# Constant products in four waits of TensorE between the router and the experts

**Profile.** The page is one execution under the profiler, slowest core; times in us unless marked ns, Lnnn a source line. Parts: engine busy times, 40 slices in busy tenths (PEclk is TensorE's granted clock), DMA queues, the critical chain, the costliest instruction groups (busy, mean ns, idle before and its releaser), DMA issues. The chain is left out here.

```text
span 2934.3 us, 31641 instructions
## 1 busy us (share of the span) xinstructions
PE 2765.0 (94%) x11363; PEld 1624.6 (55%) x11363; DVE 1839.1 (63%) x2654; ACT 764.5 (26%) x1656; POOL 1320.3 (45%) x1135
## 2 busy tenths in 40 slices
PE   7998999999999999999959996798898999999999
PEld 4554554444444444444534442467447888886885
DVE  3655886546677777565655432646558778776784
ACT  2213854611233333400221112512122111111002
POOL 1212884000277777810022001754219999995440
PEclk9999999999999999999969998799999999999999
DMA  7001331100200000020167896301211223227332
GB/s 291 22 0 50 88 101 61 72 1 0 86 1 1 1 1 1 1 73 7 72 230 312 355 386 230 123 0 58 100 72 51 80 101 108 88 82 290 119 134 81
DMA packets 151803, 288.30 MB, mean 98 GB/s; under 512 B 26680, under 2 KB 82656, under 8 KB 141792
## 3 DMA queue, kind: packets, MB, share of 16 engines
q1 hardware_dynamic: 141120, 256.71, 24.4%
q0 software_dynamic: 5760, 16.78, 1.9%
q10 hardware_dynamic: 4768, 12.79, 1.1%
HBM read 262.39 MB, written 50.08 MB: 106 GB/s over the span
## 5 line engine op out<-in xcount | busy, mean ns | idle before, releaser
L1828 POOL TENSOR_TENSOR arena_b<-arena_b 128x512 f32<-128x512 f32 x234 | 292.8, 1289 | 214.7 <-ACT arena_b L1804 214.7
L1836 DVE TENSOR_REDUCE arena_d<-ps 128x1 f32<-128x512 f32 (+1 forms) x384 | 212.2, 596 | 145.7 <-PE ps L1705 142.9
L1804 ACT ACTIVATE arena_b<-ps 128x512 f32<-128x512 f32 x266 | 144.3, 594 | 159.8 <-PE ps L1742 159.8
L1705 PE MATMUL ps<-arena_d,arena_a 64*128 64x512 f32 (+1 forms) x768 | 169.8, 523 | 0.1
L1443 PE MATMUL ps<-ring,arena_b 128*128 128x512 f32 (+1 forms) x384 | 169.1, 588 | 0.0
L1736 PE MATMUL ps<-arena_a,arena_d 64*128 64x512 f32 x640 | 168.5, 600 | 0.0
L2578 PE MATMUL ps<-ring,arena_a 128*128 128x512 f32 (+1 forms) x352 | 143.9, 602 | 3.4 <-ACT arena_a L2626 3.4
L1755 PE MATMUL ps<-arena_b,arena_d 128*64 128x512 f32 x532 | 123.2, 595 | 0.0
L4371 DVE TENSOR_TENSOR arena_d<-arena_d,arena_t 128x1024 f32<-128x1024 f32 x66 | 116.0, 1758 | 6.0
L1443 PEld LDWEIGHTS ps<-ring,arena_b 128*128 128x128 f32 x384 | 70.2, 190 | 83.7 <-issue 83.3
L1983 PE MATMUL ps<-ring,arena_c 128*128 128x512 f32 x256 | 112.2, 601 | 0.0
(11 more groups left out here) (759 smaller groups left out, 6389.6 us busy)
## 6 DMA issues: line engine op xcount, KB each, us to landing
ring<-in_w_gate SPq DMA_DIRECT2D x33, 1024.0 KB, 5.5
ring<-in_w_up SPq DMA_DIRECT2D x33, 1024.0 KB, 8.0
ring<-in_w_down SPq DMA_DIRECT2D x24, 1024.0 KB, 10.2
ring<-in_w_in SPq DMA_DIRECT2D x10, 2048.0 KB, 11.5
ring<-in_w_mod SPq DMA_DIRECT2D x32, 512.0 KB, 3.8
x_dram<-arena_b SPq DMA_DIRECT2D x24, 512.0 KB, 2.7
yslots<-arena_a ACTq DMA_DIRECT2D x24, 512.0 KB, 4.9
arena_a<-hl_dram SPq DMA_DIRECT2D x11, 1024.0 KB, 6.2
```

The lines of the kernel that those rows point to most:

```text
L1705: eng.matmul(ps[:, shared("s", u), 0:k1 - k0], qT[rows, pr, q0:q0 + P], kT[rows, pr // 2, k0:k1], start=True, stop=True).then_inc(s_S, 1)
L1804: eng.activation(prT[n % NPR], ps[:, shared("c", n), :], ACT.Exp).then_inc(s_ex, 1)
L1828: eng.tensor_tensor(acc, first, prT[n % NPR], ALU.add).then_inc(s_pa, 1)
L1836: eng.tensor_reduce(mx3[j % 2][:, t, e, piece:piece + 1], ps[:, shared("s", u), 0:k1 - k0], AX.X, ALU.max).then_inc(s_mx, 1)
```

**Timings so far.**

| what | value |
|---|---|
| median of 3 runs | 2935.27 us |
| the profiled execution's own time | 2936.25 us |
| its span in the trace | 2934.3 us |
| TensorE matmul busy (PE) | 2765.0 us, 94% |
| weight load busy (PEld) | 1624.6 us, 55% |
| VectorE busy (DVE) | 1839.1 us, 63% |
| ScalarE busy (ACT) | 764.5 us, 26% |
| GpSimd busy (POOL) | 1320.3 us, 45% |
| mean granted TensorE clock | 0.973 of full speed |

**Computes.**

```python
def hier_moe(h, p):                                  # t: 1024 tokens x 1024
    g_prob = softmax(t @ p['w_rg'] + p['b_rg'])      # 4 groups, top 1
    e_logits = (t @ p['w_re'] + p['b_re'])           # 16 experts in 4 groups
    # of the chosen group: softmax, top 2, weights that sum to 1
    combine = ...                                    # tokens x 16 weights, 2 of them not zero
    gate = einsum('td,edf->tef', t, p['w_gate'])     # w_gate, w_up: 16 x 1024 x 256
    up = einsum('td,edf->tef', t, p['w_up'])
    hid = silu(gate) * up * combine[..., None]
    return einsum('tef,efd->td', hid, p['w_down'])   # w_down: 16 x 256 x 1024
```

**Modification.** A helper issues `n` products of the identity with four copies of the identity side by side (128x128 times 128x512, float32) into one bank of the accumulator memory. It is called ahead of four waits of TensorE, with 8, 14, 13 and 21 products. The first call has a wait of its own, for the last sum that reads bank 0. In program order the calls come as 8, 14, 21 and 13.

```diff
+        def pe_repeated(eng, bank, n):
+            for _ in range(n):
+                eng.matmul(ps[:, bank, :], ident[:, :], bc(ident[:, :], 1, 4), start=True, stop=True)
+
         def pe_row(eng, piece, i):
...
                     if r >= 2:
                         pe_logits(eng, r - 2)
+            eng.wait_ge(s_wot, out_made(("p4", 3)))
+            pe_repeated(eng, 0, 8)
             pe_turn_tile(eng, LT - 1, x1[:, LT - 1, :], lambda t: eng.wait_ge(s_l1, N_L1 * (t + 1)), 0)
             pe_logits(eng, LT - 2)
             pe_logits(eng, LT - 1)
...
         def pe_router(eng):
+            pe_repeated(eng, 0, 14)
             eng.wait_ge(s_rt, 2)
...
         def pe_slot_weights(eng):
+            pe_repeated(eng, 3, 13)
             eng.wait_ge(s_place, N_WT)
...
         def pe_inverse(eng):
+            pe_repeated(eng, 0, 21)
             for j in range(2):
                 eng.wait_ge(s_place, N_ROWS - 1 + j)
```

**Predicted.** TensorE's start on the 290 us of expert slots was taken to set the end. Blocks outlasting their waits, less the higher clock's return, summed to about 8.5 us late, or some 2 more: 2944.5 us, range 2939 to 2949.

**Effect.** The kernel needs nearly the same time, 0.21% more.

| | before | with the change |
|---|---|---|
| median of 14 runs | 2935.64 us | 2942.45 us |
| lowest and highest | 2931.75 to 2940.0 us | 2938.32 to 2944.53 us |
| the profiled execution's own time | 2936.25 us | 2940.61 us |
| its span | 2934.3 us | 2938.7 us |
| mean granted TensorE clock | 0.973 | 0.981 |

The ratio is 1.0021 with a 95% interval of 1.0013 to 1.0029: slower by about 6 us, at a higher mean clock.

A forecast was written before the change was run, and what follows sets the result against it.

The forecast's parts named there:

- the step that decided the sign: In the four filled waits: a float32 product is two instructions, 0.88 us at full clock, so blocks overrun by some 22 us.
- At one instruction, 0.44 us: Alternative case for the four blocks: they last 3.5, 6.2, 9.2 and 5.7 us, inside their waits; time 2928 us.
- the first block paying for itself: At the last tile's turn and logits: these shrink from 8.6 to about 4.8 us, ending about 1 us ahead.
- the 9 and the 12.5: Predicted lateness: the third block holds the inverse back to about 9 us late, the fourth the slot weights to about 12.5.
- its sum 8.5 us: Total predicted over all four blocks and slot 0: about 8.5 us late, with nothing behind taking that up.
- 12.5 less 0.9 and 2.4: Slot weights about 12.5 us late; slot 0's turn gives back 0.9 and its gate and up product 2.4.
- slower by over 0.2%: Predicted outcome for the whole kernel time, chance 0.82, against 0.10 within 0.2% and 0.08 faster by over 0.2%.
- up to 2 us more: Allowance of some 2 us if the clock falls during the narrow logit products and the second block begins at half speed.
- the added instructions cost by their number: Rival for the 112 added instructions: half-wide products would take as long, time near 2942 us; no chance given.
- an earlier start of the experts would be lost later: Rival behind the blocks: gain lost to weight loads, half the products taking 2935.6 us or above; no chance given.
- loads or VectorE's chain set the pace: Rival on lateness before the first expert: twice the products would be partly hidden, staying under 2970 us; no chance given.
- the 7 to 8 us: Gain expected from half the products, their blocks nearly fitting the waits: about 2928 us against the kernel before.

**Why the prediction was right.**

**The main cause.** The change is slower because its blocks of products outlast the waits that they were put into; the first pays for that by the higher clock, the other three do not. A 128x512 product in float32 is two TensorE instructions of 0.43 us, 0.86 us in all (42 instructions from 1491.20 to 1509.23 us for 21 products). The 8, 14, 21 and 13 products took 7.1, 12.3, 18.2 and 11.4 us in waits that had been 4.0, 6.8, 9.5 and 6.4 us. With about half the products (4, 7, 11 and 7) the kernel took 2931.17 us, where 19 runs of the kernel before on the same chip had a median of 2937.35 us, and was faster, ratio 0.9982 (0.9973 to 0.9992). With the full numbers it was slower, 1.0021 (1.0013 to 1.0029). With twice the numbers it took 2991.03 us in one run, 48.6 us more than the change; the 56 added products at 0.86 us each are 48.2 us, and the first expert started 48.1 us later. So with the change every further microsecond of a block is on the path: no wait of TensorE is left there to hide it.

**The price of a product.** The prediction read from the expert products that a product is two instructions, and 0.88 us. That was the step that decided the sign, and it held. At one instruction, 0.44 us, it would have had all blocks inside their waits and 2928 us. The kernel with products of half the width has about that price and was faster, but only 2932.97 us against 2937.35: its blocks took 3.70, 7.98, 9.23 and 7.57 us, and in the second and fourth the granted clock was 0.78 and 0.77, so that these two still outlasted their waits. The Trainium skill, page "FP8 and Floating Point Precision", section "TensorE Precision Notes", says that true float32 takes four passes through the array. The trace agrees: 0.86 us at 2.4 GHz is some 2060 cycles for 512 columns, four times 512.

**Where the lateness arises.** The prediction had the first block paying for itself by about 1 us, then 3, 9 and 12.5 us late behind the second, third and fourth. Measured were 1.2 us early, then 3.0, 9.3 and 12.6 us late. It gave the 9 and the 12.5 without their working, and they are less than the sum of the overruns; the trace shows what takes the rest back. At the upper clock the 16 products between the second and the third block last 1.95 us in place of 3.15, and VectorE reads the inverse 0.7 us after its product starts, in place of 1.9. With the first block alone TensorE reached slot 1's turn (the transposition of its rows) 0.6 us earlier than before, so it is the other three that cost. VectorE, which had kept TensorE waiting, waits 4.3 and 7.0 us for it now.

**What the clock gives back.** With the change the granted clock is 1.00 in every window from 1465 to 1530 us, where before it was 0.50 in most from 1472 to 1520. The turn of the last tile and the logits behind it take 4.6 us in place of 8.6, and the first gate and up product 7.11 in place of 9.41. From 12.6 us behind the slot weights the lateness falls to 8.5 at slot 1's turn.

**What was mis-sized.** The prediction calls its sum 8.5 us, but the terms that it names, 12.5 less 0.9 and 2.4, add up to 9.2, and 9.2 is what the forecast of 2944.5 us lies above the median known then, 2935.27 us. The 8.5 us of the trace have a term that it does not name: before, TensorE waited 0.8 us for the gathered rows of slot 0, which with the change had landed by then. A second term that it did not have is 1.7 us: behind a wait of 3.3 us in slot 1 the clock stayed at 1.00, where it had been 0.67 before. Without these two the forecast of 9.2 would have been 6.7; the trace has 6.8 us where gate and up of slot 3 starts. The medians differ by 6.8 us too, and the ratio makes it 6.2. So the forecast was 2 us too high, inside its range, and the time came out at the edge of "slower by over 0.2%", to which the prediction gave 0.82: the cause was right, and the size was smaller than forecast. The prediction also allowed up to 2 us more, for a clock that might fall during the narrow logit products. With the change it did not fall: the second block took 12.26 us, 0.44 us an instruction. With half the products it did, and the second block took 7.95 us in place of 6.1.

**Rivals.** That the added instructions cost by their number is ruled out: with all 56 products, each half as wide, the kernel took 2932.97 us, ratio 0.9989 (0.998 to 0.9999). That an earlier start of the experts would be lost later is contradicted by the kernel with half the products: it was 4.0 us early at slot 1's turn and about 5 us faster in all. That loads or VectorE's chain set the pace does not fit with twice the products, of which nothing was hidden.

**What to carry to other kernels.**

Work that only fills a wait must be shorter than the wait as it is once the work is there, so count the instructions that one call becomes in the trace, and multiply by their spacing at the clock that the filling itself brings. Keeping TensorE at its upper clock through most of this stretch was worth about 5 us of 2935 with half the products and 3 us with products half as wide, less than the 7 to 8 us that had been worked out from the rows before. A filling that fits but leaves pauses behind it can still lose the clock for the product that matters: in the profiled execution with half the products TensorE waited 1.0, 2.0 and 1.75 us behind the last block, and the first gate and up product took 9.80 us and not 7.1. With products half as wide two waits, 1.6 and 1.75 us, did not lose it (7.10 us); each is one execution.

**What the runs showed that was not expected.**

The clock behind the 3.3 us wait in slot 1, TensorE's wait for VectorE ahead of the down product, did not follow from TensorE's work just ahead of it. In the change, and in the kernel with products of half the width, TensorE did the same instructions from the first gate and up product on, at 1.00 and to the same length, and both reached the end of the same 3.27 us wait 32.8 us after that product began. With the change the clock stayed at 1.00 behind the wait; with the narrow products it was 0.89 over the wait and 0.54 over the next 6.6 us, and 3 us were lost. Of the six profiled executions the clock fell behind this wait in four (the kernel before, half the products, half the width, the first block alone) and stayed at 1.00 in two, the change and twice the products. These two are also the ones in which TensorE had no wait from the first block to the turn of slot 0. The Trainium skill, page "TensorE: Matmul & The Clock Gate", section "What's actually happening", says that the window in which the monitor behind the clock counts runs freely and does not start anew with a kernel, so that the point at which the level changes varies between runs. That would allow such a difference. No run here separates it from the longer stretch without a wait, so the reason stays open, and so does whether those 1.7 us come in each run of the change.

Single executions of one kernel spread over some 8 us here (2931.75 to 2940.0 us before). One execution shows differences of a few us only within its trace, counted from a common row.
